# Attention and expert query linears started on x times its norm weight

**Trace summary.** How to read it: one execution, slowest core, us unless ns; L and a number is a source line. 1 busy time by engine, 2 the same in 40 slices (tenths; PEclk the granted TensorE clock), 3 DMA queues, 4 the chain that set the end, 5 groups by cost and what they waited for, 6 DMA issues and landing times.

```text
span 2240.9 us, 33726 instructions
## 1 busy us (share of the span) xinstructions
PE 1973.3 (88%) x12802; PEld 1663.6 (74%) x12802; DVE 1676.3 (75%) x2945; ACT 879.5 (39%) x1415; POOL 536.3 (24%) x477
## 2 busy tenths in 40 slices
PE   6999997999999998999999999989976767676766
PEld 5999985999999998699999999988732222222222
DVE  6886776877778767365469999666898787887765
ACT  3444446544444444464445544555421211211111
POOL 0110001211101112021111001323455454444451
PEclk7999997999999999599999999999988888888888
DMA  7878761577748776045454545433999999999996
GB/s 310 306 282 339 292 246 38 197 300 270 285 170 303 283 263 241 3 144 195 156 198 155 188 169 189 155 128 115 363 422 422 423 422 422 422 422 422 423 422 255
DMA packets 88438, 602.76 MB, mean 269 GB/s; under 512 B 9875, under 2 KB 11219, under 8 KB 21244
## 3 DMA queue, kind: packets, MB, share of 16 engines
q1 hardware_dynamic: 37276, 243.46, 30.2%
q0 software_dynamic: 37120, 268.52, 28.9%
q10 hardware_dynamic: 13920, 89.15, 10.2%
HBM read 597.86 MB, written 3.16 MB: 268 GB/s over the span
## 4 chain that ended last, share of the span: by engine, by line
PE 46%; DMA 21%; DVE 10%; issue 2%; ACT 2%; DVEq 0%; ACTq 0%; POOLq 0%
PE ps L767 32%; DMA row_pair<-in_peer_uv,mod_ring 21%; PE ps L798 4%; PE ps L1183 3%; DVE w_lo L1719 2%; DVE row_pair L2365 2%; DVE work L2142 1%; PE ps L960 1%; DVE SQ L2142 1%; DVE work L1786 1%; PE ps L830 1%; PE ps L863 1%; PE ps L962 1%; PE ps L983 1%; ACT w_hi L1205 1%
## 5 line engine op out<-in xcount | busy, mean ns | idle before, releaser
L1719 DVE TENSOR_TENSOR w_lo<-raw,w_hi 128x2048 fp32r<-128x2048 f32 (+1 forms) x248 | 525.6, 2122 | 222.5 <-ACT w_hi L1205 222.0
L1183 PE MATMUL ps<-row_pair,diag 128*128 128x512 f32 x768 | 434.9, 727 | 189.6 <-ACT diag L1686 189.6
L767 PE MATMUL ps<-HH,w_hi 128*128 128x256 f32 x2032 | 578.1, 284 | 1.0 <-DVE w_lo L1719 1.0
L767 PE MATMUL ps<-HL,w_hi 128*128 128x256 f32 x2032 | 573.4, 282 | 0.0
L767 PE MATMUL ps<-HH,w_lo 128*128 128x256 f32 x2032 | 569.8, 280 | 0.0
L1205 ACT ACTIVATE w_hi<-raw 128x2048 fp32r<-128x2048 f32 (+1 forms) x248 | 439.9, 1776 | 266.5 <-PE ps L767 219.6
L1183 PEld LDWEIGHTS ps<-row_pair,diag 128*128 128x128 f32 x768 | 173.3, 233 | 450.5 <-ACT diag L1686 240.5
L2365 DVE SCALAR_TENSOR_TENSOR row_pair<-row_pair,HTOK 128x1024 f32<-128x1024 f32 x256 | 313.6, 1226 | 131.6 <-DMA row_pair<-in_peer_uv,mod_ring 129.4
L740 POOL DMA_INDIRECT row_pair<-in_peer_uv,mod_ring x256 | 314.3, 1228 | 330.7 <-PE ps L1183 267.1
L767 PEld LDWEIGHTS ps<-HH,w_lo 128*128 128x128 f32 x2032 | 384.3, 189 | 0.0
L767 PEld LDWEIGHTS ps<-HL,w_hi 128*128 128x128 f32 x2032 | 383.4, 189 | 0.0
(11 more groups left out here) (316 smaller groups left out, 3001.0 us busy)
## 6 DMA issues: line engine op xcount, KB each, us to landing
raw<-in_f_in SPq DMA_DIRECT2D x88, 1024.0 KB, 4.9
mod_ring<-in_ada ACTq DMA_DIRECT2D x74, 1024.0 KB, 6.7
raw<-in_f_out SPq DMA_DIRECT2D x64, 704.0 KB, 5.1
raw<-in_mix_a SPq DMA_DIRECT2D x16, 1024.0 KB, 4.8
raw<-in_mix_g SPq DMA_DIRECT2D x8, 1024.0 KB, 4.8
raw<-in_pq SPq DMA_DIRECT2D x8, 1024.0 KB, 4.8
first<-in_ada ACTq DMA_DIRECT2D x4, 1024.0 KB, 10.8
raw<-in_a_q SPq DMA_DIRECT2D x4, 1024.0 KB, 6.2
```

The lines of the kernel that those rows point to most:

```text
L767: ins = mm(out_, ops[1] if left else ops[0], ops[0] if left else ops[1], start=(first and k == k0 and n == 0), stop=(last and k == k1 - 1 ...
L1183: last = mm(ps[:, 2 * t + c, :], diag[:, d, :], row_v(k)[:, c * 512:(c + 1) * 512], start=False, stop=False)
L1719: v.tensor_tensor(slot(w_lo, g), slot(raw, g), f32(slot(w_hi, g)), ALU.subtract).then_inc(low["v"], 1)
```

**Timings so far.**

- profiled execution: 2242.73 us
- its span: 2240.9 us, clock 0.923
- TensorE busy: 1973.3 us (88%)
- VectorE busy: 1676.3 us (75%)
- ScalarE busy: 879.5 us (39%)
- last FFN product to first product of `a_q`: 244.3 to 250.29 us
- the same for `b_q`: 854.8 to 860.55 us
- chain that ended last: PE 46%, DMA 21%, DVE 10%

**Reference program.**

```python
def rms_norm(x, g):
    y = x * lax.rsqrt(jnp.mean(x * x, axis=-1, keepdims=True) + EPS)
    return y * g
def modulate(h, shift, scale):
    return h * (1 + scale[:, None, :]) + shift[:, None, :]
# first block, per layer: FFN, attention, FFN
x = x + 0.5 * g1 * swiglu(modulate(rms_norm(x, norm_g[layer, 0]), sh1, sc1), ...)
h = modulate(rms_norm(x, norm_g[layer, 1]), sh2, sc2)
mix = diff_attention(h, a_w_qkv, ...)            # layer 0: q, k, v = h @ w_qkv
mix = forgetting_attention(h, b_w_q, ...)        # layer 1: q = h @ w_q
# second block: ..., cross attention, then the experts
h = rms_norm(x, norm_peer_g)
q = (h @ w_peer_q).reshape(b, s, 8, 2, 128)
sub_scores = einsum('bshpc,pnc->bshpn', q, subkeys)      # then top 16 of each
# per token and head the 16 best of 16384 experts: rows of u and v are gathered
act = gelu(einsum('chkd,cd->chk', u_sel, h)) * gates
out = einsum('chk,chkd->cd', act, v_sel)
```

**Modification.**

`a_q` and `b_q` run their first two tiles together on x times gain, an eighth of it (the attention's factor), with the shift as two extra columns: `raw_pair` walks the eight feature chunks once for four output chunks. The high and low parts of the normed x are then written over those of the raw x, chunk by chunk, as TensorE has read them. VectorE scales the four outputs by the root (`raw_scale`), and the norm's sum stands inside the pair. The splits of tiles 2 and 3 move ahead of the modulation work.

`pq` runs wholly on x times weight. Its query is never scaled; the root per token, a column of two, is the scale with which ScalarE copies the scores. Only x is transposed to token-major (not the normed x too), and the normed token-major x is made from it with one row of norm weights, loaded with two broadcasts. All outputs of `pq` are taken by ScalarE.

```diff
-        ... ("pq", 8, TILE, "dd dd aa aa aa aa aa aa".split())]
+        ... ("pq", 8, TILE, "aa")]
...
-RSET = {n: 8 * k for k, n in enumerate([2, 3, 6, N_XA, N_PEER])}
-SHIFTED = (2, 3, 6)
+RSET = {n: 8 * k for k, n in enumerate([1, 2, 3, 5, 6, N_XA, N_PEER])}
+SHIFTED = (1, 2, 3, 5, 6)
+EIGHTH = (1, 5)
...
+        RAWS = {1: (HHX, HLX), 5: (HHX, HLX), ..., N_PEER: (HHX, HLX)}
...
+            tiles("pq", 0, 3)
+            sp.wait_ge(units_done, LIN["x_o"].unit_end)
+            for t in range(TT):
+                sp.dma_start(HTOK[:, t, :], a["norm_peer_row"].partition_broadcast(P)...).then_inc(gpeer_loaded, 16)
+            tiles("pq", 3, 5)
...
 TensorE
+            def raw_pair(name, n, mid, late):
+                ln = LIN[name]
+                for t in range(RAW_TILES):
+                    tile_wait(ln.tile0 + t)
...
+                for k in range(DC):
+                    pe.wait_ge(raw_hi, RSET[n] + k + 1)
+                    for c in cs:
+                        for u in range(2):
+                            mm(outs[c], w[c // 2][u][:, k, c % 2 * P:(c % 2 + 1) * P], hi[:, k, :],
+                               start=(k == 0 and u == 0), stop=False)
+                    pe.wait_ge(raw_lo, RSET[n] + k + 1)
+                    for c in cs:
+                        last = mm(outs[c], w[c // 2][0][:, k, c % 2 * P:(c % 2 + 1) * P], lo[:, k, :], ...)
+                        if k == DC - 1:
+                            last.then_inc(units_done, 1)
+                    if k < DC - 1:
+                        last.then_inc(raw_read, 1)
+                    if k == 1:
+                        mid()
+                    if k == 6:
+                        late()
...
-            for t in range(4):
-                feat_tile("b_q", t, new="n5", mid=(lambda: mod_sum(38)) if t == 2 else None)
+            raw_pair("b_q", 5, mid=lambda: norm_sum(5), late=lambda: mod_sum(37))
+            for t in range(2, 4):
+                feat_tile("b_q", t, new="n5", raw=True, mid=None)
+                if t == 2:
+                    mod_sum(38)
...
-            raw_tile("pq", 0, N_PEER, mid=lambda: norm_sum(N_PEER))
-            raw_tile("pq", 1, N_PEER)
-            head_scores(0)
-            tok_turns(0)
-            for t in range(2, 8):
-                feat_tile("pq", t, new="n11", raw=True, mid=(lambda: head_scores(t - 1)) if t > 2 else None)
-                if t == 2:
-                    head_scores(1)
-                if t < 5:
+            raw_tile("pq", 0, N_PEER, mid=token_sums)
+            for t in range(1, 8):
+                feat_tile("pq", t, mid=lambda: head_scores(t - 1))
+                if t <= TT:
                     tok_turns(t - 1)
...
 ScalarE, shift_high
                     act.wait_ge(t_ready, 8 * n + k + 1)
+                    if n in EIGHTH and k < DC - 1:
+                        act.wait_ge(raw_read, (DC - 1) * EIGHTH.index(n) + k + 1)
+                    if n in EIGHTH and k == DC - 1:
+                        act.wait_ge(units_done, CHUNK_UNIT[LIN["a_q" if n == 1 else "b_q"].chunk0 + 3])
...
 VectorE
+            def raw_scale(name, n, set_):
+                dve.wait_ge(hl_ready, SET[set_] + DC)
+                for t in range(RAW_TILES):
+                    for m in range(2):
+                        ins = v.tensor_tensor(TX[:, 2 * t + m, 0:SEQ + 1], raw_out(name, 2 * t + m), rinv_one, ALU.mult)
+                    ins.then_inc(raw_scaled, 1)
...
+            ffn(2, "f10_in", "f10_out", MOD_L1 + 16, 5, 56, begin=lambda: raw_begin(5, 64))
+            split(LIN["b_q"].tile0 + 2)
             norm(5, X, "n5", 68)
+            split(LIN["b_q"].tile0 + 3)
             mod_take(37)
+            raw_scale("b_q", 5, "n5")
             for t in range(4):
                 mod_acc_tile(76 + t)
-                split(LIN["b_q"].tile0 + t + 2)
+                if t > 1:
+                    split(LIN["b_q"].tile0 + t + 2)
...
-            norm(N_PEER, X, rooted=lambda: pq_raw(0))
+            dve.wait_ge(token_root, 1)
+            v.reciprocal(RT, RT).then_inc(token_scale, 1)
...
             dve.wait_ge(tok_ready, 4)
+            dve.wait_ge(gpeer_loaded, 16 * TT)
+            for t in range(TT):
+                v.scalar_tensor_tensor(HTOK[:, t, :], XTOK[:, t, :], RT[:, t:t + 1], HTOK[:, t, :], ALU.mult, ALU.mult
+                                       ).then_inc(htok_ready, 1)
```

More of the change, by code:

```diff
@@ L83 @@
         ("sc_out", 4, TILE, "dd"), ("cf_out", 4, TILE, "dd"), ("mix_out", 4, TILE, "dd"),
-        ("x_q", 4, TILE, "dd dd aa aa".split()), ("x_o", 4, TILE, "dd"), ("pq", 8, TILE, "dd dd aa aa aa aa aa aa".split())]
+        ("x_q", 4, TILE, "dd dd aa aa".split()), ("x_o", 4, TILE, "dd"), ("pq", 8, TILE, "aa")]
 def low_engine(name, t):
@@ L138 @@
 N_TILES = len(TILE_UNIT)
-_SETS = ["n0", "n1", "attA", "n2", "n3", "n4", "n5", "attB", "n6", "n8", "cf", "attX", "n11"]
+_SETS = ["n0", "n1", "attA", "n2", "n3", "n4", "n5", "attB", "n6", "n8", "cf"]
 SET = {name: 8 * k for k, name in enumerate(_SETS)}
-ESET = {name: 8 * k for k, name in enumerate(["n9k", "c3", "merged", "n10"])}
+ESET = {name: 8 * k for k, name in enumerate(["n9k", "c3", "merged", "n10", "attX"])}
 RANK = {n: k for k, n in enumerate([0, 1, 2, 3, 5, 6, N_MEM, N_FINAL, N_MIX, N_XA, N_PEER])}
@@ L289, in build_program @@
         ELX = three(place("ELX", VS_AT, EXT, F32R), DC)
-        ELW = three(place("ELW", WORK_AT + 4 * KF, EXT, F32R), DC)
-        RAWS = {2: (EHX, ELX), 3: (EHX, ELX), 6: (EHX, ELX), N_XA: (HHX, HLX), N_PEER: (EHX, ELW)}
+        RAWS = {1: (HHX, HLX), 5: (HHX, HLX), 2: (EHX, ELX), 3: (EHX, ELX), 6: (EHX, ELX), N_XA: (HHX, HLX), N_PEER: (HHX, HLX)}
         first = place("first", WORK_AT + 6 * KF, 4 * TILE)
@@ L407, in build_program @@
         YS = mr(4)
+        RT = mr(TT)
         assert at_mr[0] <= 2 * TILE
@@ L463, in build_program @@
         gfin_loaded = sem("gfin_loaded")
+        gpeer_loaded = sem("gpeer_loaded")
+        token_root = sem("token_root")
+        token_scale = sem("token_scale")
+        htok_ready = sem("htok_ready")
         out_written = sem("out_written")
@@ L598, in _ @@
             ffn("f11_in", "f11_out")
-            for name in ("x_k0", "mix_a", "mix_g", "x_k1", "x_v", "mix_b", "sc_out", "cf_out", "mix_out", "x_q", "x_o", "pq"):
+            for name in ("x_k0", "mix_a", "mix_g", "x_k1", "x_v", "mix_b", "sc_out", "cf_out", "mix_out", "x_q", "x_o"):
                 tiles(name)
+            tiles("pq", 0, 3)
+            sp.wait_ge(units_done, LIN["x_o"].unit_end)
+            for t in range(TT):
+                sp.dma_start(HTOK[:, t, :], a["norm_peer_row"].partition_broadcast(P).rearrange("q a n -> q (a n)")
+                             ).then_inc(gpeer_loaded, 16)
+            tiles("pq", 3, 5)
             sp.dma_start(gfin, a["final_norm_g"].partition_broadcast(P).rearrange("q a n -> q (a n)")).then_inc(gfin_loaded, 16)
@@ L783, in feat_tile @@
                 w = wparts(g)
-                second = name in ("x_k0", "x_k1", "sc_out", "mix_out", "x_q")
-                src = (EH, EL) if second else (HH, HL)
+                second = name in ("x_k0", "x_k1", "sc_out", "mix_out", "x_q", "x_o")
+                src = (EH, EL) if second else [p_[:, :, 0:SEQ] for p_ in RAWS[N_PEER]] if name == "pq" else (HH, HL)
                 if new is not None and t == (RAW_TILES if raw else 0):
@@ L812, in feat_tile @@
                     last.then_inc(units_done, 1)
+            def raw_pair(name, n, mid, late):
+                ln = LIN[name]
+                for t in range(RAW_TILES):
+                    tile_wait(ln.tile0 + t)
+                w = [wparts(ln.tile0 + t) for t in range(RAW_TILES)]
+                hi, lo = RAWS[n]
+                cs = range(2 * RAW_TILES)
+                outs = [ps[:, OUT_BANKS[(ln.chunk0 + c) % BANKS], 0:WIDE] for c in cs]
+                for c in cs:
+                    freed_wait(ln.chunk0 + c, None)
+                for k in range(DC):
[5 more added lines that the diff above has]
+                    pe.wait_ge(raw_lo, RSET[n] + k + 1)
+                    for c in cs:
+                        last = mm(outs[c], w[c // 2][0][:, k, c % 2 * P:(c % 2 + 1) * P], lo[:, k, :],
+                                  start=False, stop=(k == DC - 1))
+                        if k == DC - 1:
[6 more added lines that the diff above has]
+                        late()
             def raw_tile(name, t, n, mid=None):
@@ L1039, in _ @@
             ffn(0, "f00_in", "f00_out", "n0", 1, 8)
-            for t in range(4):
-                feat_tile("a_q", t, new="n1", mid=(lambda: mod_sum(14)) if t == 2 else None)
+            raw_pair("a_q", 1, mid=lambda: norm_sum(1), late=lambda: mod_sum(13))
+            for t in range(2, 4):
+                feat_tile("a_q", t, new="n1", raw=True, mid=None)
+                if t == 2:
+                    mod_sum(14)
             for t in range(4):
@@ L1137, in head_scores @@
                 for t in range(TT):
```

(119 more changed lines are left out.)

45 lines of the change are left out of this document (26 added, 19 removed).

**Forecast.** It took TensorE and VectorE as both nearly full in the attention linears, and TensorE, then the row gathers, as limiting the expert query. 2230 + 5 + 9 - 8 = 2236, softened to 2235 us, between 2219 and 2246.

**Outcome.** New time over old: 1.0066, so slower.

The kernel after takes 2248.34 us (median of 5 runs, 2246.28 to 2250.22) against 2233.33 us before (5 runs, 2229.44 to 2238.49): ratio 1.0066, 95% interval 1.0048 to 1.0084, so 0.66% slower. The forecast was 2235 us with a range up to 2246, reckoned from a kernel before of 2230.0 us.

A forecast was written before the change was run, and what follows sets the result against it.

The forecast's parts named there:

- a loss of over 0.5%: Whole kernel: slower by over 0.5%, chance 0.18; within 0.5% had 0.65, faster by over 0.5% had 0.17.
- The pair's wait for the second tile's split: Attention linears' start: the paired raw tiles need tile 1's low part, made last by VectorE; first ready 3.7 us after.
- First linear: First attention linear: VectorE's late modulation work and the transfers following it cost about 5 us.
- The delay of the chain: Attention linears: VectorE's modulation work comes 7 us late, counting two splits done earlier and 1.6 us of scaling.
- the pair end 16 us after the FFN: Attention linears: VectorE's last low part and tile 3's split wait for the pair's end, about 16 us after the FFN.
- Second linear: Second attention linear: late modulation work and its transfers cost about 9 us, as VectorE's last piece there releases attention.
- Expert query: Expert query: the stretch to the last scores shrinks from 64.7 to 56.5 us, 8 us won; gathers also 8 us sooner.
- the 1.5 us of waiting for splits: Expert query: about 1.5 us of waiting on splits, counted within the 56.5 us forecast for the stretch.
- The softening of 1 us: Whole kernel: some VectorE slack should soften the sum of 2236 us to 2235 us.
- +14 and -8: Whole kernel: attention linears lose 5 and 9 us, the expert query wins 8 us.

**Why the prediction was wrong.**

**The main cause.** The change made the kernel 0.66% slower (2248.34 against 2233.33 us) because it delays VectorE's modulation work in both attention linears. VectorE has to split both weight tiles before TensorE can start the pair, then waits idle for the root, then waits again until TensorE has read the raw operand that the normed one overwrites, and only then starts on the modulation. That work starts 25.3 us after the last residual chunk instead of 11.0, in the first linear as in the second. With the first two modulation tiles of each linear moved into VectorE's idle time, and the transfers behind them issued as early, the kernel took 2233.65 us, ratio 1.0001 to the kernel before. That gives back 14.5 us. It is not the whole loss of the attention linears. About 5.6 us remain in the second one, hidden in the total by the gain of the expert query; there VectorE was busy for 38.57 of the 40.44 us from last residual chunk to attention, against 34.54 of 34.82 before. What the overwriting in place costs by itself is open, as no run writes the normed x elsewhere.

**Direction and mechanism were right.** That the attention linears lose more than the expert query wins was forecast, but as 5 us in all, and a loss of over 0.5% was given a chance of only 0.18. The pair's wait for the second tile's split was right (4.0 and 3.9 us, from a first low part forecast 3.7 us after the FFN), and so was that the modulation work comes too late behind the overwriting in place. The step that failed is the size of that delay and what it costs: with the change in the attention linears alone the kernel took 2255.49 us, 21.4 us more than before (interval 17.6 to 25.2), where the forecast had 14.

**First linear: 5 us forecast, 8.5 to 9.9 measured** (two traces of each code). The modulation sum used to stand in the middle of tile 2 and now stands behind it, where TensorE reached it 6.3 us before VectorE was ready. The forecast never looked at this place. It is not the cause itself, though: with the sum moved behind tile 3 the kernel took 2249.63 us, and TensorE waited 5.2 us for the next low weights instead. What was mis-sized is the delay of the VectorE chain behind both, and with it the clock that TensorE has after such a wait (last section): with the modulation work moved earlier this wait was gone, and the first linear got 9.6 us shorter.

**The delay of the chain: 7 us forecast, 9.7 measured** (25.3 - 11.0, less 4.6 for the two splits done earlier). The forecast had the pair end 16 us after the FFN, which is 3.7 us and 96 products of 0.12 us with less than 1 us for anything else. In the trace the last high part of the normed x, which waits for the pair's end, started 19.4 us after the last residual chunk (876.32 - 856.94). Two terms make up the difference. The norm's sum and a modulation sum, which now stand inside the pair, took 1.1 and 0.8 us (865.25 to 866.36 and 873.74 to 874.55). And the pair did not run at full speed: its first 24 products took 4.5 us (860.79 to the norm's sum at 865.25) where 24 of 0.12 us are 2.9. The granted clock of that stretch was 0.71, part of it at the lower of the two levels, 1.2 GHz, after TensorE had been idle for 3.9 us. The Trainium skill, in TensorE: Matmul & The Clock Gate, Part 1, states that the array is gated to half rate when idle and that "K is binary". The products of this case agree: they start 0.12 us apart up to 861.35, about 0.21 us apart from 861.54 to 864.77, and 0.12 us apart again from 866.66 on.

The low clock is not new with the change. The kernel before also had it behind its own gap, 0.66 in the 5 us from 860 on:

```profile
860.00:865.00 5.00, 4.45 (x25) 0.66 0.35 139
```

(columns: stretch, length, PE busy, granted clock, DMA share, GB/s). But there the norm's sum was made ahead of it, and VectorE's modulation work did not wait for those products; now it does. With the second tile split ahead of the last residual chunk the wait was 1.6 us, the clock stayed at 1.00 and the kernel took 2241.69 us, ratio 1.0021, about 10 us less than with the change as made (7.1 by the traces). So the late start of the pair is worth a large part of the loss, through the chain behind it. The two remedies, the earlier modulation work and the earlier split, were each tried alone; their gains (14.5 and 10 us) act on one chain and are not to be added.

**Second linear: 9 us forecast, 10.2 to 11.5 measured.** VectorE's last piece before attention was ready at 901.9 us and attention began at 902.0; that this piece would release attention was forecast.

**Expert query: 8 us forecast, 5.4 measured** with this part alone (2227.76 us, ratio 0.9976, interval 2.9 to 7.8 us). In the traces TensorE's stretch got 8.7 us shorter, without the 1.5 us of waiting for splits that the forecast had; the timed gain is less than that, and where the 3 us between the two go stays open: two traces with nearly the same code ahead of the expert query reach it 9 us apart, so single traces can't settle it.

**The softening of 1 us did not come.** The forecast took it that slack on VectorE would absorb part of the loss, though it also called VectorE nearly full in both linears (56.82 of 72 us busy in the first is 79%, which is not). There was slack, 4.1 to 4.4 us before the reciprocal of the root and 3.1 us around the last low part, but the modulation work stood behind these waits in VectorE's program, and in the timelines it starts only after them.

The forecast of +14 and -8 thus became +21.4 and -5.4 by the timed runs of each half, +16 in sum, with +14.7 for both together. The starting point adds to the miss: the forecast set out from 2230.0 us, the median of three runs, and five runs of the same kernel gave 2233.33. Of the 13 us between 2235 and 2248.34, about 3 are this and 10 are the change. The range ended 2 us below the measured median.

**What to carry to other kernels.**

When a product is started early on unfinished input, follow every other engine that serves both: work placed behind the new waits is delayed even if its own inputs are ready. Look at what the busiest helper does in the gaps that the new order opens; here moving two pieces of unrelated work, 5.9 us together, into a gap of 4 us in each of two linears was worth 14.5 us. And a wait that vanishes when its instruction is moved, only to come back at the next one, names the wrong engine: follow it to who is late.

**What was not expected of the hardware.**

A gap of 3.9 us ahead of the pair cost more than itself: the granted clock was 0.71 in the 5.8 us behind it, while behind a gap of 1.6 us it stayed at 1.00. The waits at the modulation sum show it more strongly. In the first linear TensorE waited 6.3 us (to 274.6) and then ran at 0.50; from there to the first score it had no longer wait than 0.6 us, so these slow products were paid in full. Kernel after, then the kernel with the first modulation tiles moved earlier, where this wait is gone:

```profile
274.50:281.00 6.50, 6.37 (x30) 0.50 0.80 290
...
264.00:270.00 6.00, 6.00 (x54) 1.00 0.72 272
270.00:276.00 6.00, 6.00 (x53) 1.00 0.91 299
```

(columns: stretch, length, PE busy, granted clock, DMA share, GB/s). The linear got 9.6 us shorter although the wait was 6.3; I put the other 3 us down to the clock, as an estimate from the spacing of the products (0.21 us for some 22 of them where it is 0.12, and a sum of 1.87 us where it is 0.95).

Whether a slow stretch costs anything depends on who is last. In the second linear the wait of 6.8 us was also followed by six microseconds at 0.50 (886 to 892 us):

```profile
880.00:886.00 6.00, 1.94 (x17) 0.94 0.61 193
886.00:892.00 6.00, 3.24 (x15) 0.50 0.87 325
892.00:902.00 10.00, 7.44 (x51) 0.83 0.31 109
```

But TensorE then waited another 2.6 us for VectorE's last piece before attention, so there the low clock was hidden behind VectorE.
